# A second block of a weight matrix kept in SBUF, in place of spread norm weights and one ring place

### Which function is being tuned?

```python
xn = rmsnorm(h, g_ffn)                                  # the second norm
q = (xn @ w_pq).reshape(c, 8, 2, 128)                   # w_pq is 1024 x 2048
s = einsum('chpd,hpkd->chpk', q, sub_keys)
...                                                     # top 16 of 128*128 products per head: eid, gate
act = gelu(einsum('chkd,cd->chk', u_emb[eid], xn))      # 128 rows of u per token
y = h + einsum('chk,chkd->cd', gate * act, v_emb[eid])  # 128 rows of v per token
```

### Which lines change?

Block 1 of w_pq gets memory of its own beside block 0, is loaded once, and serves all three tiles. The 8 KB a partition that this needs, less what was there, come from the broadcast norm weights (4 KB a partition) and the u place `third_u` (4 KB a partition). The norm weights are loaded as one row into an unused partition of `qq_t`, and TensorE multiplies a row of ones with them: once at the start into the PSUM tensor `xr_even` for tile 0, and before the second norm into two PSUM banks for each of tiles 1 and 2. For these the norm is done in two halves.

```diff
-FIRST_IN, HOT_IN, NORM_IN, POST_IN, CONSTS_IN = 16, 16 * 2, 16 * 2, 16 * 2, 16 * 4
+FIRST_IN, HOT_IN, NORM_IN, POST_IN, CONSTS_IN = 16, 16 * 2, 16 * 2, 16 * 2, 16 * 3
-RU, RV, RD = 8, 9, 4
+RU, RV, RD = 7, 9, 4
...
-        g_ffn = sb("g_ffn_sb", [128, DM])
...
-        third_u = sb("third_u", [128, DM])
-        kept_pq = sb("w_pq_kept", [128, 2 * DM])
+        kept_pq = sb("w_pq_kept", [128, 4 * DM])
...
-        kk_t = sb("kk_t", [QKD, 288])
+        kk_f = sb("kk_t", [128, 288])
+        kk_t, one_row = kk_f[0:QKD, :], kk_f[QKD:QKD + 1, 0:128]
...
-        u_ring = [first_u[:, :], more_u[:, :], third_u[:, :]] + [rows[:, i, :] for i in range(5)] + [b[:, :] for b in x_b]
+        u_ring = [first_u[:, :], more_u[:, :]] + [rows[:, i, :] for i in range(5)] + [b[:, :] for b in x_b]
...
-        qq_t = sb("qq_t", [QKD, NH, 128])
+        qq_f = sb("qq_t", [128, NH, 128])
+        qq_t = qq_f[0:QKD, :, :]
+        g_ffn_row = qq_f[QKD:QKD + 1, :, :].rearrange("p h n -> p (h n)")
...
-        first_pq = [f[:, :].rearrange("p (k c) -> p k c", k=8) for f in (kept_pq, ql_f)]
+        first_pq = [f.rearrange("p (k c) -> p k c", k=8) for f in (kept_pq[:, 0:2 * DM], kept_pq[:, 2 * DM:4 * DM])]
...
-        PLACES = {(1, "out"): (0, 1, 2, 3), (1, "pq"): (None, 1, 2, 0, 1, 2, 0, 1),
-                  (2, "out"): (0, 1, 2, 3), (2, "pq"): (None, 1, 2, 0, 1, 2, 0, 1)}
-        CHUNKS = [(t, w, c) for t in (1, 2) for w, k, n in (("out", 0, 4), ("pq", 1, 8)) for c in range(k, n)]
+        PLACES = {(1, "out"): (0, 1, 2, 3), (1, "pq"): (None, None, 2, 0, 1, 2, 0, 1),
+                  (2, "out"): (0, 1, 2, 3), (2, "pq"): (None, None, 2, 0, 1, 2, 0, 1)}
+        CHUNKS = [(t, w, c) for t in (1, 2) for w, k, n in (("out", 0, 4), ("pq", 2, 8)) for c in range(k, n)]
...
+            def spread_norm_weights(c, o):
+
+                return mm(o, one_row, g_ffn_row[:, 512 * c:512 * c + 512])
+
+            pe.wait_ge(one_ready, 1)
+            pe.wait_ge(g_row_in, 16)
+            for c in range(2):
+                i = spread_norm_weights(c, xr_even[:, 512 * c:512 * c + 512])
+            i.then_inc(g_first_spread, 1)
             pe.wait_ge(ident_in, 16)
...
                     experts.closer(4)
-                    xn2_ready.wait(pe, t)
+                    for c in range(2):
+                        b = take(pe, ("g", t, c))
+                        full(spread_norm_weights(c, b[:, :]), ("g", t, c))
+                    for c in range(2):
+                        read_done(pe, ("g", t, c))
                     transpose_x(t, "x2")
...
+                if t == 0:
+                    dve.wait_ge(g_first_spread, 1)
+                    link(V, norm(h, xr_even[:, :], o, 4))
+                for c in range(2 if t else 0):
+                    b, half = ready(dve, ("g", t, c)), slice(512 * c, 512 * c + 512)
+                    drained(norm(h[:, half], b[0:n, :], o[:, half], 4), ("g", t, c))
+                for c in range(2 if t else 0):
+                    read_done(dve, ("g", t, c))
...
+            nc.gpsimd.dma_start(g_ffn_row, bass.AP(inp["g_ffn"].tensor, inp["g_ffn"].offset, [[DM, 1], [1, DM]])).then_inc(g_row_in, 16)
...
-                    if n in (3, 7):
-                        z1_done.wait(pool, {3: 0, 7: 1}[n])
+                    if n in (2, 6):
+                        z1_done.wait(pool, {2: 0, 6: 1}[n])
...
-            load(kept_pq[:, :], inp["w_pq"][0, :, :], first_pq_in)
+            for c in range(2):
+                load(kept_pq[:, 2 * DM * c:2 * DM * (c + 1)], inp["w_pq"][c, :, :], first_pq_in)
...
-            ready(sp, ("uv", 0))
-            load(ql_f[:, :], inp["w_pq"][1, :, :], first_pq_in)
...
-            chunks(1, "pq", 1, 3, PRELOADED + 2)
+            chunks(1, "pq", 2, 3, 3 * PRELOADED)
...
-            chunks(2, "pq", 1, 8)
+            chunks(2, "pq", 2, 8)
```

More of the change, by code:

```diff
@@ L346, in build @@
         first_pq_in = sem("first_pq_in")
+        g_row_in, one_ready, g_first_spread = sem("g_ffn_row_in"), sem("row_of_ones_ready"), sem("g_ffn_spread_for_tile_0")
         loose_in, g_fin_in = sem("second_half_of_w_out_in"), sem("g_fin_in")
@@ L381, in build @@
         w_even_used = Signal("w_even_used", [c for c in CHUNKS if c[2] % 2 == 0])
-        xn2_ready = Signal("xn2_ready", tiles)
         ROOTS = [("x", 0), ("x", 1), ("x", 2), ("q", 0), ("z", 0), ("h", 0), ("z", 1), ("h", 1), ("z", 2), ("y", 0), ("h", 2), ("y", 1),
@@ L576, in chunk_wait @@
             def chunk_wait(key):
-                if key[1:] == ("pq", 0):
-                    return first_pq[0]
+                if key[1] == "pq" and key[2] < 2:
+                    return first_pq[key[2]]
                 n = CHUNKS.index(key)
@@ L1609, in norm, with second_norm @@
                 return V.scalar_tensor_tensor(out=o, in0=src, scalar=a, in1=gain, op0=ALU.mult, op1=ALU.mult)
[L1611 to L1615, removed]
-                link(V, V.reciprocal(a, a))
-                sig.send(norm(src, gain, o, 4), t)
-                sig.wait(dve, t)
+            def second_norm(t):
+                n = P[t]
+                h, o, a = x[t][0:n, :], xn2[0:n, :], small[0:n, 4:5]
+                square_ready.send(mean_square(h, DM, 4, o), ("h", t))
+                root_ready.wait(dve, ("h", t))
+                link(V, V.reciprocal(a, a))
+                if t == 0:
[6 more added lines that the diff above has]
+                    read_done(dve, ("g", t, c))
             def rope(t, src, heads, stride, o, o_stride):
@@ L2036, in x_turned @@
                                             free(g_turned[:, 4 * c:4 * c + 1], (1, 4), (0, P[t])), ALU.mult), ("x", t, c))
+            V.memset(one_row, 1.0).then_inc(one_ready, 1)
             dve.wait_ge(first_in, FIRST_IN)
@@ L2093, in _ @@
                                             free(g_ffn_turned[:, 0:1], (1, 4), (0, 128)), ALU.mult), ("x2", 0, 0))
-                rms(x[t][0:n, :], g_ffn[0:n, :], xn2[0:n, :], ("h", t), xn2_ready, t)
+                second_norm(t)
                 share(W_IN)
@@ L2207, in _ @@
             assert 16 * len(norm_consts) == NORM_IN and 16 * len(post_consts) == POST_IN
-            consts = [(g_ffn_turned[:, :], inp["g_ffn_turned"]), (short_c[:, :], cst["short"]), (g_ffn[:, :], bcast(inp["g_ffn"], DM)),
-                      (w_uv[:, :, :], inp["w_uv"])]
+            consts = [(g_ffn_turned[:, :], inp["g_ffn_turned"]), (short_c[:, :], cst["short"]), (w_uv[:, :, :], inp["w_uv"])]
             assert 16 * len(consts) == CONSTS_IN
```

### Where does the old version spend its time?

The page is one execution under the profiler, slowest core; times in us unless marked ns, Lnnn a source line. Parts: engine busy times, 40 slices in busy tenths (PEclk is TensorE's granted clock), DMA queues, the critical chain, the costliest instruction groups (busy, mean ns, idle before and its releaser), DMA issues.

```text
span 997.3 us, 13902 instructions
## 1 busy us (share of the span) xinstructions
PE 727.0 (73%) x4241; PEld 367.1 (37%) x4241; DVE 690.2 (69%) x1730; ACT 403.4 (40%) x1155; POOL 611.1 (61%) x593
## 2 busy tenths in 40 slices
PE   7999987765887878877559776876685576665444
PEld 3577545321444536644113322323132244221101
DVE  3633947988597653699978598999964355676542
ACT  1362233232666671333325434653456344142322
POOL 0100577767677776476776776767766465677670
PEclk9999999778999998998779997788677699886555
DMA  9953699999999999999999999999999999999996
GB/s 359 291 184 127 215 390 411 412 412 409 411 409 391 397 411 406 413 409 375 361 385 377 408 408 407 406 406 402 409 404 407 412 412 418 410 410 409 406 409 247
DMA packets 122779, 377.54 MB, mean 379 GB/s; under 512 B 16266, under 2 KB 40930, under 8 KB 118610
## 3 DMA queue, kind: packets, MB, share of 16 engines
q0 software_dynamic: 83568, 303.44, 77.2%
q1 hardware_dynamic: 38802, 73.00, 20.0%
q10 hardware_dynamic: 336, 0.22, 0.1%
HBM read 374.43 MB, written 2.50 MB: 378 GB/s over the span
## 4 chain that ended last, share of the span: by engine, by line
DVE 27%; DMA 23%; PE 22%; POOL 15%; issue 7%; SPq 3%; ACT 2%; POOLq 0%; ACTq 0%; DVEq 0%
PE bank L478 15%; DMA rows<-in_peer_v,eid 10%; POOL rows L2168 7%; DMA rows<-in_peer_u,eid 6%; PE acc L478 6%; DVE rows L1584 5%; POOL rows L2186 5%; DVE ql_t L1915 3%; DVE small L1914 2%; DMA first_u<-in_peer_u,eid 2%; SPq L2258 2%; DMA z<-in_cache_kv 2%; DMA x<-in_peer_u,eid 2%; PE bank L481 2%; DVE third_u L1584 1%
## 5 line engine op out<-in xcount | busy, mean ns | idle before, releaser
L478 PE MATMUL acc<-rows,spread 128*64 128x512 f32 (+1 forms) x1124 | 331.8, 710 | 141.9 <-DMA rows<-in_peer_v,eid 105.8
L2168 POOL DMA_INDIRECT rows<-in_peer_v,eid x254 | 267.0, 1051 | 125.3 <-issue 69.5
L2186 POOL DMA_INDIRECT rows<-in_peer_u,eid x162 | 174.3, 1076 | 68.7 <-issue 44.2
L478 PEld LDWEIGHTS acc<-rows,spread 128*64 128x64 f32 (+1 forms) x1124 | 84.3, 156 | 312.0 <-issue 233.3
L1584 DVE CUSTOM_DVE_ANT_0 rows<-rows,xr_even 128x1024 f32<-128x1024 f32 x89 | 108.3, 1218 | 47.5 <-DMA rows<-in_peer_u,eid 46.6
L1584 DVE CUSTOM_DVE_ANT_0 rows<-rows,xr_odd 128x1024 f32<-128x1024 f32 x73 | 89.3, 1223 | 27.2 <-DMA rows<-in_peer_u,eid 26.6
L1193 ACT ACTIVATE spread<-wide_consts,wts 128x64 f32<-128x64 f32 (+1 forms) x288 | 83.7, 337 | 4.7
L478 PE MATMUL acc<-more_v,spread 128*64 128x512 f32 (+1 forms) x140 | 68.5, 681 | 18.8 <-DMA rows<-in_peer_v,eid 12.3
L1184 ACT ACTIVATE gelus<-dots 128x2 f32<-128x2 f32 x144 | 28.6, 199 | 119.8 <-DVE dots L1584 119.3
L2186 POOL DMA_INDIRECT first_u<-in_peer_u,eid x33 | 34.2, 1036 | 62.8 <-DVE eid L2001 49.8
L1186 ACT ACTIVATE wts<-gelus,gate 128x1 f32<-128x1 f32 x288 | 69.1, 287 | 4.7
(11 more groups left out here) (295 smaller groups left out, 1273.0 us busy)
## 6 DMA issues: line engine op xcount, KB each, us to landing
wring<-in_w_pq SPq DMA_DIRECT2D x10, 1024.0 KB, 8.7
wring<-in_cache_ckv SPq DMA_DIRECT2D x40, 128.0 KB
rows<-in_w_in SPq DMA_DIRECT2D x2, 2048.0 KB, 14.7
wring<-in_w_pq SPq DMA_DIRECT2D x2, 2048.0 KB, 12.3
wring<-in_w_out SPq DMA_DIRECT2D x4, 1024.0 KB, 10.1
z<-in_w_pq SPq DMA_DIRECT2D x4, 1024.0 KB, 8.1
wring<-in_cache_kv SPq DMA_DIRECT2D x32, 128.0 KB, 16.0
rows<-in_peer_v,eid POOLq DMA_INDIRECT x254, 15.1
```

The costliest lines, as they stand in the source:

```text
L478: return T.matmul(o, lhsT=l, rhs=r, start=start, stop=stop, skip_group_check=True)
L2168: nc.gpsimd.indirect_dma_start(out=v_ring[V_PLACE[n]], out_offset=None, in_=inp["peer_v"], in_offset=bass.IndirectOffsetOnAxis(ap=eid[t][: ...
L2186: nc.gpsimd.indirect_dma_start(out=u_ring[U_PLACE[n]], out_offset=None, in_=inp["peer_u"], in_offset=bass.IndirectOffsetOnAxis(ap=eid[t][: ...
```

### How fast was the old version?

| what | value |
|---|---|
| median of 3 runs | 999.68 us |
| lowest and highest | 998.39 and 1000.75 us |
| the profiled execution: time, span | 999.13 us, 997.3 us |
| mean granted clock of TensorE | 0.842 |
| busy: TensorE, VectorE, GpSimd, ScalarE | 727.0, 690.2, 611.1, 403.4 us |
| moved | 377.54 MB, mean 379 GB/s |

### What was predicted before the run?

The transfer engines were taken to bound the kernel from about 125 to near 975 us. Loads saved 5.1, less 0.7 for the start and 0.5 for the place, gave 3.9 us off 999.7: 995.8 us, range 992.8 to 999.8.

### Faster or slower?

The kernel needs nearly the same time, 0.35% more.

The changed kernel took 1003.32 us (median of 6 runs, 1001.92 to 1003.94), the kernel before 998.69 us in the same runs (997.75 to 1000.75). The ratio is 1.0035, 95% interval 1.0022 to 1.0048: slower by a third of a per cent, where 995.8 us had been forecast. The ratio is estimated from all runs and differs a little from the ratio of the medians: 0.35% is 3.5 us, the medians lie 4.6 us apart. The profiled execution took 1003.53 us, with a span of 1001.3 us.

What follows compares the result with a forecast made beforehand.

Steps and rivals of the forecast that it cites:

- the loads saved: Two of ten 1024 KB w_pq loads leave the row-fetch stretch, for tiles 1 and 2: 2.10 MB, 5.1 to 5.2 us.
- the start products: Two one-row matmuls at the very start: 1.9 us in all, partly in TensorE's initial wait, charged 0.7 us.
- the start's 384-column matmuls: At the start, 0.72 us each, used to price the new one-row matmuls by columns at 0.96 us each.
- Bytes count there: From about 125 to near 975 us some 6 MB is queued; an engine's wait counts only if the queue runs dry.
- One u place fewer: In the row fetches, sixteen places remain against eleven or twelve rows in flight; charged 0.5 us.
- The count of rows in flight: Row fetches: median 15.1 us from issue to landing at some 400 GB/s, so eleven to twelve rows of 0.524 MB.
- The prediction's rival: Shorter ring starves transfers at five VectorE handovers, 6.5 us, plus 1.9 us at the start: 1003.0 us; slower given 0.12.
- The earlier load of the second kept block: In the first stage, before the row fetches; given nothing, like the 0.5 MB broadcast of the norm weights.
- Tile 1's second norm: Took 1.29 us with TensorE idle 3.14 us; spreading hides, halved norm costs perhaps 0.3 us a tile, under transfers.

### Why was the prediction wrong?

The kernel became slower by 0.35% by the ratio of the runs (3.5 us; 4.6 us by the medians, 1003.3 against 998.7). The cause is two costs of like size, which together outweighed the gain; taking out either of them brought the kernel back to the time of the kernel before.

The first is the work that the change put at the very start: TensorE's two one-row products, which spread the norm weights for tile 0, with their wait for the row. They took 3.75 us, began at 6.12 us and pushed the first product with `w_in` from 8.82 to 13.07 us. With these products alone taken out (VectorE filled their place with ones) the kernel went from 1.0035 to 0.9996 of the kernel before; in two other pairs of kernels that differ in them alone the difference was 0.34% and 0.38%. That is 3.4 to 3.9 us by the ratios, and 2.8 and 3.1 us by the medians of the latter two pairs.

The second is the ring place given up together with the loads saved. With the place put back (and half of the kept second block not loaded) the kernel went from 1.0035 to 0.9989, 0.46%. With both costs out of the way the loads fewer were worth 0.45%; so 4.5 us gained, 3.4 to 3.9 and 4.6 us lost leave 3.5 to 4.0 us lost, as measured.

Between the forecast, 3.9 us faster, and this lie 7.4 to 8.5 us. About 3 of them are the price of the start products. About 4 are the loads and the place, which were to bring 4.6 us together and brought 0.4 (0.9996 of the kernel before, with the start products out). So two steps failed: one in its size, the price of the start, and one in its mechanism, the loads saved and the place given up taken as two separate terms.

- **The start products were charged 0.7 us and cost 3.4 to 3.9.** The first step that failed is "the start's 384-column matmuls took 0.72 us each, so by columns 0.96 us each, 1.9 us in all, partly in TensorE's initial wait". The row read 1.44 us for two records, but the code issues one product there: a float32 product is two records in the trace. So the two products of 512 columns were four records of 0.94 us, as the row "x4, 3.75 us" shows. The Trainium skill's page "FP8 and Floating Point Precision", in its section "TensorE Precision Notes", says that true FP32 takes four passes through the array; the two records for one product agree with there being more than one, and no run here tells how many passes a record holds. Nor did TensorE's initial wait hide any of it: the row of weights arrived at 6.12 us, later than the identity matrix at 5.13, so the wait grew by 1 us. After it TensorE is busy nearly without a break until the first gather (97.1 of the 98.9 us from 8.82 us on before the change, 97.4 of the 99.1 from 13.07 us on after it), so what is put in front moves that gather: 107.7 to 112.2 us. The traces show this only where nothing else intervenes: in the three kernels with the start products the first gather came at 111.3 to 112.2 us, in the five without at 107.6, 107.7, 109.5, 110.9 and 112.3, and in the last three TensorE's clock was lower between 60 and 75 us.

- **"Bytes count there" was right only with a full ring.** The step was 2.10 MB at 400 to 410 GB/s, 5.1 us. With the start products out and eight places kept, the kernel with the two loads fewer took 0.9955 of the kernel before, 4.5 us; the rest of the change, its halved norm for one, is in that kernel too and so cost little. With seven places the loads brought far less: 0.9996 without the start products, against 1.0006 for the kernel before with only its ring shortened; 0.1%, within the error. In the changed kernel the queue of transfers ran dry, and there the bytes saved bought nothing.

- **"One u place fewer leaves sixteen places against the eleven or twelve rows in flight; I charge 0.5 us" failed as a separate term.** This is the step that was wrong in its mechanism. Alone the place cost 0.06% (interval from 0.07% faster to 0.20% slower), as charged. Together with the loads fewer it cost 0.46%, of which the traces put up to 0.9 us to the half block that was not loaded; another pair of kernels gave 0.41%, with up to 3.3 us of it ahead of the first gather in the traces. The count of rows in flight was an average; what matters is the longest stall. During tile 1's query product GpSimd waits 8 to 10 us for a v place and soon after for a u place, 1.71 us with eight places and 4.57 with seven. In the kernel before the queue lived over that, on one more u row and on a 1 MB load issued within the stall. With either of them left there is no such hole (share 1.02 over 25 us, 408 and 412 GB/s; 0.99 and 375 GB/s, about half the loss of rate, in one more kernel with eight places); with both gone the share fell to 0.88 and 342 GB/s, 4.4 us of transfers. The prediction's rival, 1003.0 us for a shorter ring that starves the transfers at five handovers of VectorE (6.5 us) and the full 1.9 us at the start, came near the measured 1003.3 partly by luck: there was one hole of 4.4 us and not five of 1.3, and the start cost about twice as much.

- **"The earlier load of the second kept block ... I give them nothing" held only behind the start products.** Net of the broadcast that is gone, 0.5 MB more is loaded before the store of tile 0's index keys, for which ScalarE waits before a softmax. This wait ended at 61.4 to 62.6 us in the four traced kernels with the whole block loaded early, at 59.4 to 60.6 in the other four. Behind the start products it was short (0.8 to 1.6 us); in the two kernels without them it was 5.94 and 7.72 us, and TensorE's pause grew from 1.33 to 1.91 and 3.68 us. That the load causes it was not tested alone.

- **Tile 1's second norm was sized well enough.** The spreading took 1.98 us there and hid behind the mean square; the norm in two halves took 1.41 us, before 1.29.

- **What stays open.** Issuing the fifth block of w_pq later, within the stall, halved the hole (share 0.95) and in the traces shortened the part after the first gather by 3.5 and 2.1 us, but the runs were no faster: 1.0045 with the start products and 1.0007 without. So it is shown that the deep hole needs the missing place and the missing load together, and that the place put back gives the time back; that the hole is what costs this time is argued from the traces, and the held load speaks against its being the whole of it. A trace is one execution, and the runs of one kernel scatter by 2 to 8 us (without the start products three lie at 994 to 996 us and seven at 1000 to 1002.5).

### What carries over to other kernels?

Before pricing an instruction by a row, divide its count by what the code issues there: a float32 product was two records. A stage whose busiest engine runs without a break passes on what is put in front of it, here 3 to 4 us, even where the stage behind it is bound by something else. And a transfer-bound stage pays for fewer bytes only while the queue outlasts its longest stall: check buffers and loads together, since the place alone was free here (0.06%), the loads alone gained 4.5 us with the start clear, and the two together brought almost nothing.

### What did the runs show of the hardware?

- A product with one row of weights took as long as one with 128: 0.94 us a record of 512 columns at the start (3.75 us for four), and 0.92 for the first products with `w_in` (2.77 us for three). Later the same records take half, 0.50 us in tile 1 (1.98 us for four), with the granted clock shown as 1.00 at the start; the clock column did not show what doubled them. At a granted clock of 0.50, from 64 to 70 us in the kernel before with seven places, sixteen records of 128 columns took 3.78 us, against 2.05 at 1.00, nearly the same factor; that the start ran at the lower level too is argued, not shown.

- Between 60 and 75 us, in tile 0's softmax, TensorE's granted clock was 1.00 in some executions and lower in others. The windows of the kernel before, and then of the same kernel with seven u places, show no other difference that would explain it:

```profile
60.00:75.00 15.00, 13.24 (x114) 11.04 (x114) 7.40 (x15) 10.52 (x40) 0.00 (x0) 1.00 0.22 72
```

```profile
60.00:75.00 15.00, 13.34 (x79) 11.08 (x79) 6.46 (x12) 8.85 (x32) 0.00 (x0) 0.77 0.20 70
65.00:70.00 5.00, 5.00 (x24) 4.78 (x23) 2.16 (x4) 2.01 (x8) 0.00 (x0) 0.50 0.00 0
```

In both TensorE had been idle for 1.33 us near 63 us, waiting for VectorE; in the second the clock then stood at 0.50 until about 70 us (the last line), and the second group of four transposes behind the pause took 1.06 us instead of 0.66. In the execution without the start products and with the load held back the idle was 3.68 us and the clock 0.66. The Trainium skill's page "TensorE: Matmul & The Clock Gate", section "What's actually happening", gives the clock gate two states, 1.2 and 2.4 GHz; a mean of 0.77 over 15 us is then a part of the stretch at the lower level, and the line at 0.50 and the longer transposes agree. The first gather came at 107.7 us in the first execution and at 109.5 in the second. Some of the scatter among runs of one kernel may come from there; no run here isolates it.
